# SSM parameter prep inside the RMSNorm pipeline, and the input projection by token block

### What is the reference?

```python
h = rmsnorm(x, g_pre[i])                      # x: (2048 + 16, 1024) per core
proj = h @ w_in                               # w_in: (1024, 6144)
s_x = proj[..., 3072:3584]                    # input of the SSM branch
# SSM branch: 32 groups x 64 complex states, scan over 2048 tokens
dt = jnp.exp(log_dt)[:, None]
mag = jnp.exp(a_re * dt)
lb_re, lb_im = mag * jnp.cos(a_im * dt), mag * jnp.sin(a_im * dt)
n_re, n_im = lb_re - 1.0, lb_im
den = a_re * a_re + a_im * a_im
f_re = (n_re * a_re + n_im * a_im) / den
f_im = (n_im * a_re - n_re * a_im) / den
bb = f * b                                    # complex, per group
s_t = lb * s_{t-1} + bb @ u_t                 # u = s_x; complex scan
y = Re(c @ s) + d * u                         # then gelu, two gates, w_ps
# outputs: the trunk's y, the new convolution rows, the last SSM states
```

### What was edited?

The prep becomes a generator with a `yield` after each part; the RMSNorm pipeline calls it once before each of its 19 steps, and what is left is run after the last step. The weight block of the projection and the parameters are asked for before the first x tile. The barrier between RMSNorm and projection is gone, and the projection runs with the token block as the outer loop and waits for the tiles of its block alone. The state staging buffer is now the scratch big0 of the complex products (one key for both), hb has two buffers instead of three, junk is bf16. After the scan one barrier is gone; the sample states are staged in two halves of Gc. The bias row b_pg is loaded in the last stage.

```diff
-    def pipeline(stages, n):
+    def pipeline(stages, n, between=None):
         for t in range(n + len(stages) - 1):
+            if between is not None:
+                between()
...
-        stA = ExitStack(); stacks.append(stA)
...
-        pipeline([sA1, sA2, sA3], len(ttiles))
-        ck(1)
-        hT_keys = [("hT", h, ti) for h in range(2) for ti in range(len(ttiles))]
-        P.barrier()
-        stA.close()
-
         stC = ExitStack(); stacks.append(stC)
         sx = sb("sx", [4, TT], BF16, stC)
         wi = load_w(w_in, 6144, 8, 3072, 512)
-        for oc in range(4):
-            for (cs, cn) in tblocks:
-                pb = nextps()
-                mm_fm(wi, 8, oc * 128, hT, "hTall", cs, cn, pb)
...
-        stage = sb("stage", [2048], F32, stP)
         tA = [sb("tA%d" % i, [256], F32, stP) for i in range(9)]
         big0 = sb("big0", [9 * 256], F32, stP)
+        stage = big0
         big1 = sb("big1", [9 * 256], F32, stP)
...
+            magA, tauA, cosA, sinA = lam_prep(PAt, 256, tA, "PAt", "A_")
+            yield
+            lrA, liA, frA, fiA = f_prep(PAt, 256, tA, magA, cosA, sinA, "PAt", "A_")
+            yield
...
+            for k in range(1, 8):
+                cmul(gk(k, 0), gk(k, 1), gk(k - 1, 0), gk(k - 1, 1), lrA[:], liA[:], b0, b1,
+                     [("Gc", k - 1, 0), ("Gc", k - 1, 1), "A_dt", "A_tmp"], [("Gc", k, 0)], [("Gc", k, 1)])
+                yield
...
+            cmul(hcv(0), hcv(1), cbb(0), cbb(1), lpb(0), lpb(1), h0, h1, ["CBt"] + LpKeys, ["Hc0"], ["Hc1"], neg_im=True)
+            yield
+
+            for comp, sd in ((0, st_re), (1, st_im)):
+                P.dma("sync", lambda e, sd=sd: e.dma_start(out=V(stage, 0, NS, 0, [[1, 2048]]), in_=sd.ap()), W=["cm_t0"])
+                pb = nextps()
+                for qg in range(16):
+                    P.op("tensor", lambda e, qg=qg, pb=pb: e.matmul(
+                        V(PS[pb], 0, 128, qg * NS, [[1, NS]]),
+                        V(stage, 0, NS, qg * 128, [[1, 128]]),
+                        V(ident_f, 0, NS, 0, [[1, NS]]), start=True, stop=True),
+                        R=["cm_t0", "ident_f"], W=[("ps", pb)])
...
+        pipeline([sA1, sA2, sA3], len(ttiles), between=lambda: next(pgen, None))
+        for _ in pgen:
+            pass
+        ck(1)
+
+        for (cs, cn) in tblocks:
+            tis = [ti for ti, (r0, nt) in enumerate(ttiles) if cs <= r0 < cs + cn]
+            hkeys = [("hT", h, ti) for h in range(2) for ti in tis]
+            for oc in range(4):
+                pb = nextps()
+                for k in range(8):
+                    P.op("tensor", lambda e, k=k, oc=oc, cs=cs, cn=cn, pb=pb: e.matmul(
...
+                        R=[("wb", wi)] + hkeys, W=[("ps", pb)])
...
-        P.barrier()
-        stL.close()
-        stO = ExitStack(); stacks.append(stO)
-        soT = sb("soT", [2048], F32, stO)
         for comp, dd in ((0, sre_p), (1, sim_p)):
...
-                    out=V(soT, 0, NS, i4 * 512, [[1, 512]]), in_=V(PS[pb], 0, NS, 0, [[1, 512]]), func=AF.Copy),
-                    R=[("ps", pbs[i4])], W=["soT"])
+                    out=V(Gc, 0, NS, comp * 2048 + i4 * 512, [[1, 512]]), in_=V(PS[pb], 0, NS, 0, [[1, 512]]), func=AF.Copy),
+                    R=[("ps", pbs[i4])], W=Gkeys)
```

More of the change, by code:

```diff
@@ L215, in build_program @@
     ident_f = sb("ident_f", [128], F32)
-    bpg_b = sb("bpg_b", [D], BF16)
     ones_b = sb("ones_b", [128], BF16)
@@ L234, in build_program @@
     P.dma("gpsimd", lambda e: e.dma_start(out=ident_b[:], in_=ident_d.ap()), W=["ident_b"])
-    P.dma("gpsimd", lambda e: e.dma_start(out=V(bpg_b, 0, 1, 0, [[1, D]]),
-                                          in_=DR(rows, 3 * D, [[0, 1], [1, D]])), W=["bpg_b"])
     P.dma("sync", lambda e: e.dma_start(out=cv8[:], in_=colv8.ap()), W=["cv8"])
@@ L307, in sA3 @@
-        def sA3(ti):
-            r0, nt = ttiles[ti]; b = ti % 3
-            for half in range(2):
-                pb = nextps()
[L311 to L321, removed]
@@ L370, in build_program @@
         P.dma("sync", lambda e: e.dma_start(out=BBt[:], in_=BB.ap()), W=["BBt"])
[L372 to L398, removed]
-            P.op("vector", lambda e: e.tensor_tensor(t7[:], li[:], a_im, ALU.mult), R=[pre + "tmp", pk, pre + "den"], W=[pre + "t7"])
-            P.op("vector", lambda e: e.tensor_tensor(fr[:], fr[:], t7[:], ALU.add), R=[pre + "cos", pre + "t7"], W=[pre + "cos"])
-            P.op("vector", lambda e: e.tensor_tensor(fr[:], fr[:], den[:], ALU.mult), R=[pre + "cos", pre + "den"], W=[pre + "cos"])
-            P.op("vector", lambda e: e.tensor_tensor(fi[:], li[:], a_re, ALU.mult), R=[pre + "tmp", pk], W=[pre + "sin"])
-            P.op("vector", lambda e: e.tensor_tensor(t7[:], nr[:], a_im, ALU.mult), R=[pre + "nr", pk, pre + "cos"], W=[pre + "t7"])
-            P.op("vector", lambda e: e.tensor_tensor(fi[:], fi[:], t7[:], ALU.subtract), R=[pre + "sin", pre + "t7"], W=[pre + "sin"])
-            P.op("vector", lambda e: e.tensor_tensor(fi[:], fi[:], den[:], ALU.mult), R=[pre + "sin", pre + "den"], W=[pre + "sin"])
-            return lr, li, fr, fi
@@ L408, in cmul @@
-        def cmul(o_re, o_im, a_re, a_im, b_re, b_im, t0, t1, R, Wre, Wim, neg_im=False):
-            P.op("vector", lambda e: e.tensor_tensor(t0, a_re, b_re, ALU.mult), R=R, W=["cm_t0"])
-            P.op("vector", lambda e: e.tensor_tensor(t1, a_im, b_im, ALU.mult), R=R, W=["cm_t1"])
-            P.op("vector", lambda e: e.tensor_tensor(o_re, t0, t1, ALU.subtract), R=["cm_t0", "cm_t1"], W=Wre)
-            P.op("vector", lambda e: e.tensor_tensor(t0, a_re, b_im, ALU.mult), R=R + Wre, W=["cm_t0"])
-            P.op("vector", lambda e: e.tensor_tensor(t1, a_im, b_re, ALU.mult), R=R + Wre, W=["cm_t1"])
-            if neg_im:
-                P.op("vector", lambda e: e.scalar_tensor_tensor(o_im, t0, -1.0, t1, ALU.mult, ALU.subtract), R=["cm_t0", "cm_t1"], W=Wim)
-            else:
-                P.op("vector", lambda e: e.tensor_tensor(o_im, t0, t1, ALU.add), R=["cm_t0", "cm_t1"], W=Wim)
@@ L427, in build_program @@
-        for k in range(1, 8):
-            cmul(gk(k, 0), gk(k, 1), gk(k - 1, 0), gk(k - 1, 1), lrA[:], liA[:], b0, b1,
-                 [("Gc", k - 1, 0), ("Gc", k - 1, 1), "A_dt", "A_tmp"], [("Gc", k, 0)], [("Gc", k, 1)])
-        Gkeys = [("Gc", k, c) for k in range(8) for c in range(2)]
-        magB, tauB, cosB, sinB = lam_prep(PBt, 16, tB, "PBt", "B_")
-        lrB, liB, frB, fiB = f_prep(PBt, 16, tB, magB, cosB, sinB, "PBt", "B_")
-        def lp(k, comp):
-            return V(LpB, 0, 128, (comp * 9 + k) * 16, [[1, 16]])
@@ L436, in build_program @@
-        P.op("vector", lambda e: e.memset(lp(0, 0), 1.0), W=[("LpB", 0)])
-        P.op("vector", lambda e: e.memset(lp(0, 1), 0.0), R=[("LpB", 0)], W=[("LpB", 0)])
-        P.op("vector", lambda e: e.tensor_copy(lp(1, 0), lrB[:]), R=["B_dt"], W=[("LpB", 1)])
-        P.op("vector", lambda e: e.tensor_copy(lp(1, 1), liB[:]), R=["B_tmp", ("LpB", 1)], W=[("LpB", 1)])
-        tb0 = tB[9][:]; tb1 = tB[10][:]
-        for k in range(2, 9):
-            cmul(lp(k, 0), lp(k, 1), lp(k - 1, 0), lp(k - 1, 1), lrB[:], liB[:], tb0, tb1,
-                 [("LpB", k - 1), "B_dt", "B_tmp"], [("LpB", k)], [("LpB", k)])
@@ L444, in build_program @@
-        LpKeys = [("LpB", k) for k in range(9)]
-        rho8 = tB[11]; tau8 = tB[12]
-        P.op("vector", lambda e: e.tensor_tensor(rho8[:], magB[:], magB[:], ALU.mult), R=["B_mag"], W=["rho8"])
-        P.op("vector", lambda e: e.tensor_tensor(rho8[:], rho8[:], rho8[:], ALU.mult), R=["rho8"], W=["rho8"])
-        P.op("vector", lambda e: e.tensor_tensor(rho8[:], rho8[:], rho8[:], ALU.mult), R=["rho8"], W=["rho8"])
-        P.op("vector", lambda e: e.tensor_scalar(tau8[:], tauB[:], 8.0, None, ALU.mult), R=["B_th"], W=["tau8"])
@@ L450, in build_program @@
-        P.op("vector", lambda e: e.tensor_scalar(tb0, tau8[:], MAGIC, -MAGIC, ALU.add, ALU.add), R=["tau8"] + LpKeys, W=["cm_t0"])
-        P.op("vector", lambda e: e.tensor_tensor(tau8[:], tau8[:], tb0, ALU.subtract), R=["tau8", "cm_t0"], W=["tau8"])
-        def bc16(t):
-            return V(t, 0, 128, 0, [[1, 16], [0, 16]])
-        def q16(t, comp):
-            return V(t, 0, 128, comp * 256, [[16, 16], [1, 16]])
-        g0 = V(big0, 0, 128, 0, [[16, 16], [1, 16]]); g1 = V(big1, 0, 128, 0, [[16, 16], [1, 16]])
@@ L469, in build_program @@
-        cmul(hcv(0), hcv(1), cbb(0), cbb(1), lpb(0), lpb(1), h0, h1, ["CBt"] + LpKeys, ["Hc0"], ["Hc1"], neg_im=True)
-        for comp, sd in ((0, st_re), (1, st_im)):
-            P.dma("sync", lambda e, sd=sd: e.dma_start(out=V(stage, 0, NS, 0, [[1, 2048]]), in_=sd.ap()), W=["stage"])
-            pb = nextps()
-            for qg in range(16):
-                P.op("tensor", lambda e, qg=qg, pb=pb: e.matmul(
-                    V(PS[pb], 0, 128, qg * NS, [[1, NS]]),
-                    V(stage, 0, NS, qg * 128, [[1, 128]]),
```

(201 more changed lines are left out.)

21 lines of the change are left out of this document (removed).

### Where does the old version spend its time?

How to read it: one execution, slowest core, us unless ns; L and a number is a source line. 1 busy time by engine, 2 the same in 40 slices (tenths; PEclk the granted TensorE clock), 3 DMA queues, 4 the chain that set the end, 5 groups by cost and what they waited for, 6 DMA issues and landing times.

```text
span 1623.0 us, 18190 instructions; the slowest of 8 cores (1610.4 to 1623.0 us)
## 1 busy us (share of the span) xinstructions
PE 1166.6 (72%) x5704; PEld 528.3 (33%) x5704; DVE 600.7 (37%) x1259; ACT 640.0 (39%) x1242; POOL 106.9 (7%) x199
## 2 busy tenths in 40 slices
PE   1281079696966476999964888888848699469995
PEld 1141024142433222444442333333323244134432
DVE  3307762525250132221212111111288644127676
ACT  5430231524313495221125333333136411159984
POOL 0000210110200000010000000000000000102221
PEclk9995557585767687999987999999979899779998
DMA  4500000000025302321035100000001103523331
GB/s 152 127 10 0 3 1 0 1 1 1 1 39 3 44 1 40 52 38 19 1 96 83 27 1 0 1 0 1 1 0 27 26 1 53 106 73 93 106 99 62
DMA packets 37404, 56.33 MB, mean 35 GB/s; under 512 B 6799, under 2 KB 29727, under 8 KB 37085
## 3 DMA queue, kind: packets, MB, share of 16 engines
q0 software_dynamic: 23504, 22.07, 9.5%
q1 hardware_dynamic: 13805, 33.08, 7.9%
HBM read 68.30 MB, written 10.82 MB: 49 GB/s over the span
## 4 chain that ended last, share of the span: by engine, by line
PE 55%; ACT 16%; DVE 13%; issue 7%; DMA 7%; POOL 0%; DVEq 0%; ACTq 0%; SPq 0%; POOLq 0%
PE ps L265 19%; PE ps L914 11%; ACT dg L898 4%; PE ps L671 4%; PE ps L544 4%; PE ps L1008 4%; PE ps L1159 3%; PE ps L1063 2%; ACT SLi L531 2%; ACT sx L688 2%; PE ps L679 2%; DMA sre_s<-soT 1%; DMA pd<-pp 1%; PE ps L644 1%; DVE u_t L988 1%
## 5 line engine op out<-in xcount | busy, mean ns | idle before, releaser
L265 PE MATMUL ps<-hT,wb 128*128 128x512 bf16 (+1 forms) x1920 | 368.5, 343 | 58.3 <-ACT cz L970 30.5
L914 PE MATMUL ps<-u_t,dg 128*128 128x512 bf16 x992 | 230.7, 392 | 22.6 <-ACT vs_b L921 22.6
L265 PEld LDWEIGHTS ps<-hT,wb 128*128 128x128 bf16 x1920 | 163.2, 98 | 251.3 <-issue 78.1
L914 PEld LDWEIGHTS ps<-u_t,dg 128*128 128x128 bf16 x992 | 98.3, 100 | 145.7 <-issue 37.5
L938 DVE TENSOR_TENSOR acc<-acc,ps 128x512 f32<-128x512 f32 (+1 forms) x40 | 23.3, 583 | 262.4 <-PE ps L932 186.8
L544 PE MATMUL ps<-sx,SLi 128*128 128x256 bf16 x256 | 118.1, 630 | 0.0
L921 ACT ACTIVATE u_t<-ps,cv 128x512 bf16<-128x512 f32 x32 | 21.9, 684 | 184.8 <-PE ps L914 184.8
L1063 PE MATMUL ps<-wb,m_t 128*128 128x512 bf16 (+1 forms) x272 | 67.1, 403 | 17.8 <-DMA wb<-w_pg 17.8
L898 ACT ACTIVATE dg<-ident_f,cwt 128x128 bf16<-128x128 f32 x248 | 73.2, 388 | 12.7 <-DVE vs_f L880 12.7
L553 PE MATMUL ps<-sx,SLi 128*128 128x16 bf16 x32 | 1.4, 174 | 100.3 <-ACT SLi L531 100.3
L671 PE MATMUL ps<-sx,BDk 128*128 128x256 bf16 x144 | 70.2, 627 | 3.8 <-DVE ytmp L691 3.8
(11 more groups left out here) (270 smaller groups left out, 1651.2 us busy)
## 6 DMA issues: line engine op xcount, KB each, us to landing
wb<-w_in POOLq DMA_DIRECT2D x12, 1024.0 KB, 12.3
xt<-xp SPq DMA_DIRECT2D x16, 512.0 KB, 3.5
xd<-xp SPq DMA_DIRECT2D x16, 512.0 KB, 4.5
y_p<-yo SPq DMA_DIRECT2D x16, 512.0 KB, 2.9
wb<-w_pc POOLq DMA_DIRECT2D x2, 1024.0 KB, 16.7
wb<-w_out POOLq DMA_DIRECT2D x2, 1024.0 KB, 14.1
wb<-w_pg POOLq DMA_DIRECT2D x2, 1024.0 KB, 13.6
conv_s<-cache SPq DMA_DIRECT2D x1, 1856.0 KB, 10.6
```

What stands on the lines that cost most here:

```text
L265: P.op("tensor", lambda e, k=k: e.matmul(V(PS[pbank], 0, 128, 0, [[1, cn]]), V(buf, 0, 128, k * 512 + col_in_buf, [[1, 128]]), V(act, 0, 1 ...
L914: P.op("tensor", lambda e, k=k, pb=pb: e.matmul(V(PS[pb], 0, 128, 0, [[1, 512]]), V(d_, 0, 128, k * 128, [[1, 128]]), V(u_t, 0, 128, c * U ...
```

### How fast was the old version?

| what | value |
|---|---|
| time, median of 2 runs | 1627.87 us (1621.81 to 1633.93) |
| the profiled execution's own time | 1624.5 us |
| its span, slowest core | 1623.0 us |
| spans of the 8 cores | 1610.4 to 1623.0 us |
| mean granted TensorE clock by core | 0.844 to 0.848 of full |
| PE busy / DVE busy / ACT busy | 72% / 37% / 39% |

### What happened to the run time?

Change in run time: -2.4%.

The changed kernel takes 1585.27 us (median; 1580.17 to 1591.69), the kernel before 1623.33 us in the same comparison. That is 38 us less between the medians; the ratio is 0.9758 with a 95% interval of 0.9729 to 0.9787, or 2.4% faster. The profiled execution of the changed kernel took 1591.25 us, about 6 us over its median.

What follows compares the result with a forecast made beforehand. Before the scan, a serial chain of engines waiting for each other bounds the kernel; after the change VectorE bounds the RMSNorm stretch. 1625 - 22 (scan start) - 26 (stores) = 1577 us, range 1555 to 1600 us.

Steps and rivals of the forecast that it cites:

- The stores after the scan: At the scan's end: without the barrier, scattered final-state stores start under the remaining matmuls; about 26 us saved.
- with two staging halves nothing waits between: At the sample-state stores after the scan: no copy waits for a store; part of the about 26 us saved.
- Later stages are unchanged: Behind the state stores at the scan's end: no change in time, nothing added to the sum.
- The start of the scan: Ahead of the scan: weight load off the chain, prep inside RMSNorm; SLi near 168 us instead of 190.7, 22 us saved.
- The state chain: Between Hc and the projection: two loads and two transposes, the slower 6.98 us, about 17 us in series, uncovered.
- The way to the other side: TensorE clock drops, projection takes 60 us, stores end behind the scan, late loads cost 10 us: 1635 us; slower 0.02.

### Why was the forecast right, and where it was mis-sized?

The forecast was 1577 us (1555 to 1600), 48 us less than before; 1585 us came, 38 us less. The change is faster for two causes, and both were named. The larger is the barrier after the scan: with it gone, the stretch from the scan's end to the gate matmuls fell from 35.1 to 11.9 us, and with that barrier put back alone it was 34.9 us and the kernel took 1603.86 us. The other is the start of the scan, its first expansion of Gc into SLi, which moved from 190.5 to 173.1 us. A cost that the forecast put at nothing took some of it back: the last block of the scan became 3.5 us longer.

**The stores after the scan, forecast 26 us, measured 23.2 us.** The mechanism was right. Before, the two scattered stores of the final states, 8 KB each, landed 21.9 and 30.1 us after they were issued, and the first 128 KB store of the sample states, issued behind them, took 24.2 us, where the second took 2.6 us. In the changed kernel the scattered stores are issued under the scan's last matmuls, at 455.6 instead of 512.5 us, and the sample states no longer wait for them. The mis-sized step was "with two staging halves nothing waits between": the copies into the second half still wait for the first half's store, as both halves share their keys. That wait is now one undisturbed store, 2.5 us, which is most of the missing 2.8 us. The halves as written bring nothing: with the barrier back and both halves in place the stretch was 34.9 us, against 35.1 us with one buffer. The Trainium skill ("DMA: Bandwidth & Descriptors", Rules for kernel authors) says that a strided last dimension is lowered to one descriptor per element. The trace agrees: between 450 and 490 us the queue of these two stores moved 4128 packets for 0.02 MB, and the two hold 4096 elements.

**"Later stages are unchanged": not in the scan's last block.** The scattered stores under the scan are not free. On every one of 24 cores with the barrier (the kernel before and two runs) that block took 67.9 us, on every one of 24 without it 68.1 to 75.6 us; the changed kernel's mean is 71.4 us, and putting the barrier back alone brought 67.9 us again. On the slowest core VectorE stood idle for 3.78 us before its last cast of BDk, an operand of the block's last matmuls, against 1.65 us before the change; TensorE waited for that cast, its granted clock was 0.50 (1.2 GHz) from 465.9 us to past the block's end, and eight of its matmuls took 1.71 us instead of 0.88. What VectorE waited for is not shown. One candidate is in the trace: while the stores ran, two packets of the queue named instruction, 16 KB each, took 1.7% of 16 engines' 40 us, 10.9 us together; in the kernel before, two such packets took 0.3%, 1.9 us. With the scan's 3.1 us the parts sum to 17.4 + 23.2 - 3.1 = 37.5 us, against 38.1 us between the medians. The stages behind the stores show no change beyond noise: 1073.4 us in the profiled execution of the changed kernel, 1068.1 to 1068.7 us in the four other runs, 1070.6 us before.

**The start of the scan, forecast 22 us, measured 17.4 us.** The forecast put Hc, the last product of the prep, at 117 us, then the loads and transposes of the sample states (17 us), then the projection up to SLi (34 us). Two terms were short and one was long. Hc was ready at 120.0 us on the slowest core, since the first x tile landed at 23.1 instead of 20 us. The state chain took 20.3 us: the forecast's 17 us only comes out if one transpose takes 6.98 us and the other the 3.74 us that it took before, at a granted clock of 1.00 right behind the projection; in the changed kernel both stand ahead of the projection and took 7.0 us. From the projection's start to SLi 32.8 us went by on the mean core, with 36 to 37 us on two cores whose granted clock fell to 0.81 inside the projection.

The mechanism holds, but the forecast put the parts into one sum and so hid what each is worth. Asking for the weight early, alone in the kernel before, is worth 12.4 us (SLi at 178.1 us, 1611.85 us in all). Interleaving hides 31.0 us (without it SLi starts at 204.1 us). The rest of the change at this place costs 26.0 us; this is the difference of those two runs, so that 12.4 + 31.0 - 26.0 = 17.4 us closes by construction. By the chains of waits the 26 us are mainly the 20.3 us in which the state transposes now stand uncovered between Hc and the projection, where before they ran under the prep, and a first tile that lands 9.6 us later than with the early weight alone (23.1 against 13.5 us), as the four parameter tables, 1.2 MB, go ahead of it; no run takes the two apart. With the states' loads and transposes moved ahead of Hc, TensorE runs the projection beside Hc and the kernel takes 1564.47 us, a ratio of 0.9652 instead of 0.9758.

**The way to the other side did not occur, but not because the clock held.** It had the sparse TensorE work lower the clock and the projection take 60 us. By their durations, the state transposes ahead of the projection ran at the lower level, 1.2 GHz, and so did the first matmuls of the projection, in the changed kernel and before. It did not last: on the slowest core the first 11 matmuls took 634 ns each and the next 20 took 379 ns (medians). So the projection took 30.2 to 31.6 us on six cores, as long as the 30.05 us before. On the other two it took 35.7 and 36.4 us, at a granted clock of 0.81 from 149.5 us on; no core of the other profiled executions shows this, and its cause stays open.
